# VectorE makes all four quarter adds and the feed-forward gain products; GpSimd makes a different first low part at one stage

### Which function is being tuned?

```python
def rms_norm(x, g):
    y = x * lax.rsqrt(jnp.mean(x * x, axis=-1, keepdims=True) + 1e-6)
    return y * g

# first block
x = x + rms_norm(mixed @ w_out, mix_post_g)                       # n = 0, product "wo"
h = rms_norm(x, cross_pre_g);  ...
x = x + rms_norm(o @ w_co, cross_post_g)                          # n = 1, product "co"
h = rms_norm(x, ffn_pre_g);    gate, up = split(h @ w_ffn_in)
x = x + rms_norm((silu(gate) * up) @ w_ffn_out, ffn_post_g)       # n = 2, product "Fo"
# second block
h = rms_norm(x, norm_mix_pre); z = h @ w_in_2                     # its first part is "K0"
...
x = x + rms_norm(mixed @ w_out_2, norm_mix_post)                  # n = 3, product "W"
h = rms_norm(x, norm_ffn_pre)
x = x + rms_norm((silu(h @ w_gate) * (h @ w_up)) @ w_down, norm_ffn_post)   # n = 4, product "Ho"
```

### What does the change do?

VectorE adds all four quarters to X, each with one instruction that scales and adds. The scaling on ScalarE and the quarter add on GpSimd are gone at all five ends. In the two feed-forward stages the products with the norm weights (quarters 0 to 2, 128x1024 each) go from GpSimd to VectorE. At K0 GpSimd makes the low part of the first slot, after all adds to X of that end, and VectorE that of the second; before it was the other way round. TensorE's transposes and the stores wait for VectorE's adds alone, and one small transposition (row_task) stands half a slot later.

```diff
@@ which low parts GpSimd makes
-        on_pool = {i for n in ("cq", "co0", "co1", "Fg0", "K0", "Hg0") for i in groups[n][1:2]}
+        on_pool = {i for n in ("cq", "co0", "co1", "Fg0", "Hg0") for i in groups[n][1:2]} | {first("K0")}
@@ tensor, norm
-                    if i // 2 < 3:
-                        g.wait_ge(s_xv, 6 * (n - 1) + 3 * blk + i // 2 + 1)
-                    else:
-                        g.wait_ge(s_xp, 2 * (n - 1) + blk + 1)
+                    g.wait_ge(s_xv, 8 * (n - 1) + 4 * blk + i // 2 + 1)
@@ tensor, row_task
-                yield first(NORMED[n]) + (6, 8.5)[n == 0]
+                yield first(NORMED[n]) + (6.5, 8.5)[n == 0]
@@ scalar
-            def post_norm(n, b, third, last_quarter):
-
-                g.wait_ge(s_prs, 2 * n + b + 1)
-                r = stat(f"post_scale{n}{b}", 1)
-                act(last_quarter, last_quarter, scale=r).then_inc(s_psc, 1)
-                act(third, third, scale=r).then_inc(s_pth, 1)
@@ scalar, tokens
-                    g.wait_ge(s_tmul, done + 2)
-                    post_norm(n, b, M23[:, b, 1024:1536], M23[:, b, 1536:2048])
@@ scalar, ffn
                             square(k, 3)
-                            g.wait_ge(s_flast, 2 * f + k + 1)
-                            g.wait_ge(s_fgain, 3 * f + 3)
-                            post_norm(n, k, M23[:, k, 1024:1536], LAST[k])
@@ vector
-            def post_add(n, b):
-
-
+            def post_add(n, b, last_quarter):
                 g.wait_ge(s_prs, 2 * n + b + 1)
-                for c in range(2):
-                    x = X[:, b, 512 * c:512 * c + 512]
-                    stt(x, M23[:, b, 512 * c:512 * c + 512], stat(f"post_scale{n}{b}", 1), x,
+                for c in range(4):
+                    x, m = X[:, b, 512 * c:512 * c + 512], M23[:, b, 512 * c:512 * c + 512]
+                    stt(x, m if c < 3 else last_quarter, stat(f"post_scale{n}{b}", 1), x,
                         ALU.mult, ALU.add).then_inc(s_xv, 1)
-                x = X[:, b, 1024:1536]
-                g.wait_ge(s_pth, 2 * n + b + 1)
-                tt(x, M23[:, b, 1024:1536], x, ALU.add).then_inc(s_xv, 1)
@@ vector, tokens
                     gain(b, 3, unit[f"{name}3", 0])
-                    post_add(n, b)
+                    g.wait_ge(s_tmul, done + 2)
+                    post_add(n, b, M23[:, b, 1536:2048])
@@ vector, ffn
+                        def gain(j):
+
+                            m = M23[:, :, 512 * j:512 * j + 512]
+                            g.wait_ge(s_fsq, 8 * f + 2 * j + 2)
+                            g.wait_ge(s_gb, (48, 80)[f])
+                            tt(m, m, GB[:, :, 512 * j:512 * j + 512].broadcast_to([P, 2, 512]), ALU.mult).then_inc(s_fgain, 1)
+
                         def add_each(banks, q, low):
                             add(0, banks)
                             add(1, banks)
+                            if c:
+                                gain(c - 1)
 
                         def half(k):
                             if k:
                                 g.wait_ge(s_slot, last(f"{tag}o2_3") + 1)
                             else:
-                                g.wait_ge(s_fsq, 8 * f + 6)
+                                gain(2)
...
                             g.wait_ge(s_fgain, 3 * f + 3)
-                            post_add(n, k)
+                            g.wait_ge(s_flast, 2 * f + k + 1)
+                            post_add(n, k, LAST[k])
@@ gpsimd, upto
                     g.wait_ge(s_hi, i + 1)
+                    if i == first("K0"):
+
+                        g.wait_ge(s_xv, 8 * 2 + 8)
                     g.tensor_tensor(RL[:, h, 0:m], RAW[:, i % NR, 0:m], RH[:, h, 0:m].bitcast(F32),
                                     ALU.subtract).then_inc(s_lo_p, 1)
@@ gpsimd, post
                     power(stat(f"post_scale{n}{b}", 1), stat(f"post_mean{n}{b}", 1), 1).then_inc(s_prs, 1)
-                    x = X[:, b, 1536:2048]
-                    g.wait_ge(s_psc, 2 * n + b + 1)
-                    m = LAST[b] if n in (2, 4) else M23[:, b, 1536:2048]
-                    g.tensor_tensor(x, m, x, ALU.add).then_inc(s_xp, 1)
@@ gpsimd, ffn
-                        if p == 2:
-                            m, cs = M23[:, :, 512 * c:512 * c + 512], slice(512 * c, 512 * c + 512)
-                            g.wait_ge(s_fsq, 8 * f + 2 * c + 2)
-                            g.wait_ge(s_gb, (48, 80)[f])
-                            g.tensor_tensor(m, m, GB[:, :, cs].broadcast_to([P, 2, 512]), ALU.mult).then_inc(s_fgain, 1)
@@ sync, the stores
-                for c in range(3):
+                for c in range(4):
                     cs = slice(512 * c, 512 * c + 512)
-                    g.wait_ge(s_xv, 6 * 4 + 3 * b + c + 1)
+                    g.wait_ge(s_xv, 8 * 4 + 4 * b + c + 1)
                     g.dma_start(ov[:, b, cs], X[:, b, cs]).then_inc(s_out, 16)
-                g.wait_ge(s_xp, 2 * 4 + b + 1)
-                g.dma_start(ov[:, b, 1536:2048], X[:, b, 1536:2048]).then_inc(s_out, 16)
```

More of the change, by code:

```diff
@@ L263, in build @@
         s_tsq, s_tmul = sem("tokens_squared"), sem("tokens_gained")
-        s_pv, s_prs, s_psc = sem("post_mean_made"), sem("post_scale_made"), sem("post_last_scaled")
-        s_part, s_pth = sem("post_part_made"), sem("post_third_scaled")
-        s_xv, s_xp = sem("x_added_by_vector"), sem("x_added_by_pool")
+        s_pv, s_prs, s_part = sem("post_mean_made"), sem("post_scale_made"), sem("post_part_made")
+        s_xv = sem("x_added")
         s_c_m, s_c_a, s_c_v = sem("cross_by_tensor"), sem("cross_by_scalar"), sem("cross_by_vector")
```

### What does the profiler show before the change?

One profiled execution on the slowest core, in us unless ns is written; L12 is line 12 of the kernel. 1 busy time (PEld: TensorE's weight loads), 2 busy tenths in 40 slices (PEclk: granted clock), 3 DMA queues, 4 the chain that ended last, 5 costly groups with the idle time before them and its releaser, 6 DMA issues.

```text
span 2845.6 us, 37251 instructions
## 1 busy us (share of the span) xinstructions
PE 2813.2 (99%) x15204; PEld 2430.0 (85%) x15204; DVE 1762.8 (62%) x1984; ACT 1407.3 (49%) x1718; POOL 94.4 (3%) x71
## 2 busy tenths in 40 slices
PE   8999999999999999999999999999999999999998
PEld 7888888888888888887888888888888888888887
DVE  6778865666545555556678755666566655655556
ACT  6655454664444443445445545454454444444444
POOL 0000000110000000002001000000010000000001
PEclk9999999999999999999999999999999999999999
DMA  9555455556565666655545565666656656566665
GB/s 307 155 166 163 136 182 179 173 175 200 178 205 180 189 197 198 186 183 174 165 149 158 168 192 153 195 195 191 192 184 186 199 193 192 179 188 203 187 190 163
DMA packets 432091, 522.66 MB, mean 184 GB/s; under 512 B 18032, under 2 KB 346144, under 8 KB 431280
## 3 DMA queue, kind: packets, MB, share of 16 engines
q1 hardware_dynamic: 430304, 512.62, 58.2%
q0 software_dynamic: 1328, 7.42, 0.7%
q10 hardware_dynamic: 288, 0.24, 0.0%
HBM read 518.11 MB, written 2.11 MB: 183 GB/s over the span
## 4 chain that ended last, share of the span: by engine, by line
PE 94%; DVE 2%; issue 1%; ACT 1%; DMA 1%; POOL 0%; ACTq 0%; DVEq 0%; POOLq 0%
PE PS L482 94%; DVE RL L1418 1%; PE PS L485 1%; DMA RAW<-in_w_ffn_out 0%; DVE AR L1418 0%; ACT RH L951 0%; DVE X L1418 0%; DVE X L1424 0%; ACT SP L951 0%; DMA RAW<-in_w_ffn_down 0%; POOL ST L2058 0%; DMA GC<-in_gains 0%; ACT A_HL L951 0%; ACT AR L951 0%; POOL RL L2036 0%
## 5 line engine op out<-in xcount | busy, mean ns | idle before, releaser
L1418 DVE TENSOR_TENSOR RL<-RAW,RH 128x1024 fp32r<-128x1024 f32 x955 | 1163.8, 1231 | 876.0 <-ACT RH L951 871.1
L951 ACT ACTIVATE RH<-RAW 128x1024 fp32r<-128x1024 f32 (+1 forms) x961 | 1004.6, 1057 | 955.8 <-PE PS L482 526.8
L482 PE MATMUL PS<-A_HL,RH 128*128 128x512 f32 (+1 forms) x3280 | 795.1, 393 | 8.7 <-ACT RH L951 7.7
L482 PEld LDWEIGHTS PS<-A_HL,RH 128*128 128x128 f32 (+1 forms) x3280 | 602.3, 189 | 128.6 <-issue 9.0
L482 PE MATMUL PS<-RH,A_HL 128*128 128x512 f32 x1728 | 538.3, 390 | 0.5 <-DVE RL L1418 0.5
L482 PE MATMUL PS<-B_HL,RH 128*128 128x512 f32 x1856 | 444.3, 391 | 0.5 <-DVE B_HL L1424 0.5
L482 PE MATMUL PS<-A_HL,RL 128*128 128x256 f32 (+1 forms) x3280 | 437.7, 284 | 0.0
L482 PEld LDWEIGHTS PS<-A_HL,RL 128*128 128x128 f32 (+1 forms) x3280 | 422.4, 191 | 17.9 <-DVE RL L1418 0.6
L482 PEld LDWEIGHTS PS<-B_HL,RH 128*128 128x128 f32 x1856 | 340.9, 188 | 66.6 <-DVE B_HL L1424 0.7
L482 PEld LDWEIGHTS PS<-RH,A_HL 128*128 128x128 f32 x1728 | 324.4, 188 | 68.6 <-DVE RL L1418 0.9
L482 PE MATMUL PS<-RL,A_HL 128*128 128x512 f32 x864 | 336.2, 389 | 0.0
(11 more groups left out here) (110 smaller groups left out, 979.1 us busy)
## 6 DMA issues: line engine op xcount, KB each, us to landing
RAW<-in_w_in SPq DMA_DIRECT2D x288, 512.0 KB, 4.0
RAW<-in_w_ffn_in SPq DMA_DIRECT2D x176, 512.0 KB, 4.5
RAW<-in_w_ffn_out SPq DMA_DIRECT2D x88, 512.0 KB, 4.7
RAW<-in_w_ffn_gate SPq DMA_DIRECT2D x88, 512.0 KB, 4.5
RAW<-in_w_ffn_up SPq DMA_DIRECT2D x88, 512.0 KB, 4.5
RAW<-in_w_ffn_down SPq DMA_DIRECT2D x88, 512.0 KB, 4.7
RAW<-in_w_out SPq DMA_DIRECT2D x64, 512.0 KB, 4.6
RAW<-in_w_branch_b SPq DMA_DIRECT2D x32, 512.0 KB, 4.4
```

Of the source, the lines that this page charges most:

```text
L482: return g.matmul(o, l, r, start=start, stop=stop, skip_group_check=True)
L951: return g.activation(o, i, f, bias=bias, scale=scale, accum_out=accum)
L1418: return g.tensor_tensor(o, a, b, f)
```

### How fast was the old version?

| | value |
|---|---|
| median of 3 runs | 2848.21 us (2845.07 to 2850.89) |
| profiled execution | 2847.43 us, its span 2845.6 us |
| TensorE (PE) busy | 2813.2 us, 99% of the span |
| VectorE (DVE) busy | 1762.8 us, 62% |
| ScalarE (ACT) busy | 1407.3 us, 49% |
| GpSimd (POOL) busy | 94.4 us, 3%, 71 instructions |
| granted TensorE clock, mean | 0.997 of full speed |
| chain that ended last | PE 94%, DVE 2%, issue 1%, ACT 1%, DMA 1% |

### What was expected?

TensorE, busy for 99% of the span, was taken to bound the kernel, so only five stage ends could pay: 1.1 + 0.6 + 0.5 = 2.2 us (0.08%), giving 2846.0 us, within 2841 to 2851.5.

### What happened to the run time?

| | before | after |
|---|---|---|
| median of 9 runs | 2848.21 us (2845.07 to 2850.89) | 2840.62 us (2837.21 to 2841.74) |
| span of the profiled execution | 2845.6 us | 2839.3 us |

A forecast was written before the change was run, and what follows sets the result against it.

The forecast's parts named there:

- step 1: Feed-forward stages: the moved gain products, about 1.2 us each, fall into VectorE's 2.00 us gaps before low parts, costing nothing.
- Step 2: Four ends leading into a norm: with four scaling adds VectorE is free some 0.15 us earlier, 0.6 us in all.
- Step 3: End into K0: without VectorE's low part of 1.21 us the last add and the chain behind come 1.1 us earlier.
- the argument for a slower time: K0's refill: first RAW buffer free about 7 us later, TensorE waits some 4 us, time about 2852 us; slower: chance 0.05.
- Step 4: Last end: the closing store, issued at 2842.31 us, can go about 0.5 us earlier.
- Step 5: Small transposition of the row scale, half a slot later: the prediction gave it no term in its sum.
- the largest term of the forecast: End into K0: taking VectorE's low part away brings the last add and its chain 1.1 us earlier.

### Why the direction was right and the size was wrong

**The main cause.** The change gained 7.6 us (2848.21 to 2840.62 us, ratio 0.997, interval 0.996 to 0.998) and not the 2.2 us that were forecast. The gain has no single source. About two thirds come from taking off GpSimd the products with the norm weights and the quarter adds. Both read SBUF while VectorE has an instruction with two SBUF inputs to do, and VectorE then stands still: three subtractions took 4.83 us beside such a product and 3.59 us without it. Such a subtraction makes the "low part" of 1024 columns of weights, which TensorE must have and which frees the buffer for the next load. With the six gain products alone moved to VectorE the kernel was 2.8 us faster (ratio 0.999, interval 0.9981 to 0.9999). With the quarter adds alone moved, and the small turn of the row scale half a slot later, it was 3.7 us faster (ratio 0.9987, interval 0.9978 to 0.9996), of which the traces give the turn about 1.0 us. With only the two low parts at the start of the second block (K0) swapped between VectorE and GpSimd it was 0.3 us faster, which is not told from nothing (0.999 to 1.0008). The three add up to 6.8 us. For the products the standstill is shown as the cause by the two experiments told in step 1; for the adds it is read from durations alone.

**Step 1, the moved products "cost nothing": right for what arrives, and blind to what leaves.** On VectorE each product takes 1.22 us, in a gap before a low part, as forecast. This is the step that failed most. The prediction never asked what the same products had cost on GpSimd, since that engine was 3% busy and off the chain, though it had named the same collision for the adds ("as GpSimd was adding at the same time"). They cost about 2.1 us in the first feed-forward stage and 0.9 us in the second: its last output passes took 68.71, 64.51, 65.33 and 67.25 us in four traces with the products on GpSimd and 64.37 us in all three with nothing of the kind on GpSimd, those of the second stage 46.73 to 47.02 us against 46.01 us. The path is this. A product on GpSimd takes 2.4 us; VectorE's subtraction, started 0.9 us into it, hardly gets on until it ends, and takes 2.57 us instead of 1.23 us, so a low part comes about 1.3 us late. The low part frees a buffer, so the load behind it starts late too, and there are only three buffers. Behind the second product of the first feed-forward stage the load that ScalarE next waited for was there at 1294.91 us before and at 1292.35 us after, 2.6 us apart, while TensorE was only 0.8 us apart. The delays added up: TensorE lost nothing after the first product, 0.5 us after the second and 2.2 us after the third (1.88 us of it as one wait), and 1.6 us more at a lower clock just behind that stall. That the late low parts make the loads late is read from the trace of the kernel before. ScalarE's row before, and the same row after:

```profile
1294.91 1.06 ACT L951 ACTIVATE RH<-RAW 128x1024 fp32r<-128x1024 f32 x1 [3.80 <-DMA RAW<-in_w_ffn_out]
```

```profile
1292.35 1.06 ACT L947 ACTIVATE RH<-RAW 128x1024 fp32r<-128x1024 f32 x1 [2.23 <-DMA RAW<-in_w_ffn_out]
```

The evidence lay in a row that the prediction quoted for another purpose: three low parts in 4.83 us, at 1.23 us each elsewhere.

A spare product on GpSimd, whose result nobody used, brought the three subtractions in 4.84 us and a wait of TensorE of 1.30 us back into the changed kernel; a fill of the same length (2.35 us) brought neither. The times of these two kernels, 0.9982 and 0.9979 of the kernel before, do not tell them apart; their last output passes do, 66.04 and 64.37 us. This agrees with what the Trainium skill states on the page "SBUF — State Buffer", section "Who interferes with whom": VectorE with two SBUF inputs contends with a GpSimd instruction that reads SBUF, and not with one that only writes it. The runs agree for this pair of instructions, with 4.84 us beside the product and 2.36 + 1.23 us beside the fill.

**Step 2, four ends at 0.15 us each, 0.6 us: too small by two or more.** The sum was wrong on its own numbers: two adds in 1.41 us and quarter 2 in 1.71 us ended 3.09 us after the first began, four at 0.7 us take 2.81 us, and that is 0.28 us and not 0.15 us, 1.1 us at four ends. In a row the four take 2.74 us, 0.66 us apart. From the first add to the first instruction of the norm VectorE now needs 2.65 us (497.09 to 499.74 us), where it needed 3.01 us (496.24 to 499.25 us). The stretch from the last product of a stage to the first of the next shrank by 0.28 us at the ends of the two mixing stages and by 0.58 us at the end of the cross attention, within 0.01 us in every trace of each kind. At the end into the second block (K0) it went from 8.90 to 7.92 us with the adds moved and to 7.19 us with everything; part of the first two ran at a lower clock.

**Step 3, the low part of K0's first slot leaves VectorE, 1.1 us: right at its place, and mostly spent.** The add of the last product follows the start of TensorE's last product after 0.43 us instead of 1.52 us. VectorE's low part of the second slot then runs into GpSimd's of the first and takes 2.12 us instead of 1.2 us. That this pair meets was not foreseen, though it is the same collision as in step 1. It also stands in the middle of the norm's work on VectorE: the first four of sixteen instructions begin 1.7 us earlier than in the kernel before, the other twelve 0.3 us later. The first slots of K0 took 16.72 us, with the swap alone and with the whole change, against 15.93 us in the one trace with the old order that ran there at the full clock. So some 0.8 of the 1.1 us was given back, by that one trace, and the swap alone measured 0.3 us. The 4 us of the argument for a slower time, a late refill of the first buffer, did not come.

**Step 4, the last end, 0.5 us: right in kind, 0.8 us in size.** From the start of the last product to the end of the span it took 9.61 to 9.82 us in the four traces with the old adds and 8.79 to 8.81 us in the four with the new.

**Step 5, not in the sum: the turn of the row scale half a slot later, about 1.0 us.** TensorE waited 0.91 us for ScalarE there in the kernel before. In half a slot it does eight more products, about 1 us of work, and waits less: 0.91 to 1.45 us in the three traces with the old place, 0 to 0.55 us in the five with the new. The prediction put this line of the diff at nothing without a reason. Moved alone it took the first slots of the first feed-forward stage to 27.55 us from 28.37 to 28.91 us; its time could not be told from that of the kernel before (0.9992 to 1.0011).

**What remains uncertain.** The sum of the stretches is 2.1 + 0.9 (products), 1.1 + 0.8 (adds, without K0) and 1.0 (turn), 5.9 us, and at K0 the end and the first slots, 8.90 + 16.49 = 25.39 us, became 7.19 + 16.72 = 23.91 us, 1.5 us less. That makes 7.4 us, but the 1.5 us are not parted cleanly between adds, swap and clock. TensorE's clock adds noise of its own: granted 0.87 of full speed between 1300 and 1313 us in the kernel before, behind the 1.88 us stall, with products 0.43 us apart instead of 0.23 us (1.2 GHz instead of 2.4 GHz); and 0.77 between 1355 and 1370 us in the kernel after against 0.89 in the kernel before. There the same 100 products took 21.98 us after and 20.37 us before, and 18.82 us in the one trace at the full clock. Together with some 0.9 us of small differences elsewhere this is why the two profiled spans are 6.3 us apart where the stretches of the table add up to 8.9 us. The size of the whole is itself known to some us: 7.6 us by the medians, 8.5 us by the ratio, and the changed kernel with the idle fill, which has nearly the same stretches, was 6.0 us faster by its ratio (0.9979). The windows:

```profile
1300.00:1313.00 13.00, 11.12 (x42) 8.73 (x42) 8.59 (x11) 5.31 (x8) 2.38 (x1) 0.87 0.56 175
```

```profile
1355.00:1370.00 15.00, 15.00 (x60) 11.94 (x60) 3.74 (x4) 3.13 (x4) 0.00 (x0) 0.77 0.35 104
```

(Columns: stretch, length, busy us of PE, PEld, DVE, ACT and POOL, granted clock, DMA share, GB/s; the first of before, the second of after.)

### What carries over to other kernels?

Price what a moved piece of work cost where it was, not only what it costs where it goes. An engine that is 3% busy can hold another one up: look for instructions whose mean or merged duration is longer than the same instruction elsewhere (4.83 us for three against 1.23 us for one), and for what ran beside them. Read every line of the diff: a wait of 0.9 us, moved half a slot, was worth in the traces about as much as the largest term of the forecast. And where one trace shows a stall, a second trace tells whether its size is typical; here the same products cost TensorE 0.1 to 4.3 us in four traces.

### What did the runs show of the hardware?

- A product of 128x1024 on GpSimd (2.40 us, inputs in SBUF) holds up VectorE's `tensor_tensor` with two SBUF inputs: a subtraction begun 0.9 us into it takes 2.57 us instead of 1.23 us and ends 1.08 us after the product. A fill of 128x2688 (2.35 us) does not hold it up. VectorE's duration in the profile includes the standstill.
- The same collision meets the pair of low parts: VectorE's takes 2.12 us instead of 1.2 us. The norm's instructions on VectorE, with one input in PSUM, are not slowed by GpSimd's low part: in the kernel before four took 1.65 us, mostly ahead of it, and twelve 4.79 us, partly beside it, some 0.40 us each in both.
- A 128x512 scale-and-add on VectorE lasts 0.75 us, and in a row of four one starts every 0.66 us (2.74 us in all).
